# FFN weight tiles: four split slots, two for up tiles and two for down tiles, in place of a ring of three

## The edit

There is a fourth split slot, over the memory that attention uses for `w_t`. In the FFN, up tiles take two slots in turn and down tiles two others, and `free_at` says for each place in the group of six how many tiles TensorE must have begun. Both counts of a down are now given at its first two products, and the products of every down stand in plain order. GpSimd's loop goes by groups of six, in stretches for the stages. Loads, the two raw buffers, and the order of tiles and splits are as they were.

```diff
+SLOTS = 4
+GROUP = 6
+def slot_of(n):
+    layer, m = ffn_place(n)
+    if layer is None:
+        return (n - T_QKV + 2 if n >= T_QKV else n) % RING
+    r = (m - 4) % GROUP if 4 <= m < N_FFN - 2 else m % 4 % 2
+    up, down = ((0, 1), (2, 3)) if layer == 0 else ((1, 2), (0, 3))
+    return up[r % 2] if r < 4 else down[r - 4]
+
+def free_at(n):
+    layer, m = ffn_place(n)
+    if layer is None:
+        return n if n == T_QKV + 1 else n - 1
+    if m < 6:
+        return n
+    if m >= N_FFN - 2:
+        return n - 1
+    return (n - 2, n - 1, n, n, n - 3, n - 4)[(m - 4) % GROUP]
...
-            def split_tile(n, slot, ring, nth):
-                pool.wait_ge(raw_loaded[slot], nth * 16)
-                pool.wait_ge(w_used, n + 1)
+            def split_tile(n, like, i=0, stride=0):
+                raw_n, w = like % RAW, slot_of(like)
+                pool.wait_ge(raw_loaded[raw_n], i * (16 * stride // RAW) + (like // RAW + 1) * 16)
+                pool.wait_ge(w_used, i * stride + (free_at(like) + RING - 1))
                 pool.sem_inc(split_begun, 1)
...
-            def down(tile, ring0, k0, name, trip, slot, group, early_release):
-                order = [(f, kk) for f in range(KC) for kk in range(2)]
-                if early_release:
-                    order[-4:] = [(KC - 2, 0), (KC - 1, 0), (KC - 2, 1), (KC - 1, 1)]
-                release = (KC - 2, 1) if early_release else (KC - 1, 1)
-                for f, kk in order:
+            def down(tile, like, k0, name, trip, slot, group):
+                for f in range(KC):
                     s = (k0 + f + 1) % 2
...
-                                   j == 0 and (f, kk) in (order[0], release))
+                                       f == kk == 0 and j < 2)
...
-                        down(i * 12 + (r0 + 4), r0 + 4, k0 + 4, name, i, n, i * 2 + (g0 + n), n == 1)
+                        down(i * 12 + (r0 + 4), r0 + 4, k0 + 4, name, i, n, i * 2 + (g0 + n))
```

More of the change, by code:

```diff
@@ L48, with ffn_place @@
 N_TILES = T_FFN1 + N_FFN
-RAW, SPLIT = 2, 3
-UNROLL = RAW * SPLIT
+RAW, RING = 2, 3
+SLOTS = 4
+UNROLL = RAW * RING
+GROUP = 6
+def ffn_place(n):
+    for layer, t0 in enumerate((T_FFN0, T_FFN1)):
+        if t0 <= n < t0 + N_FFN:
+            return layer, n - t0
+    return None, n
+def slot_of(n):
[14 more added lines that the diff above has]
+    return (n - 2, n - 1, n, n, n - 3, n - 4)[(m - 4) % GROUP]
 PAIRS = FC // 2
@@ L157, in build @@
         raw = [sb(f"raw{n}", [P, D]) for n in range(RAW)]
-        w_hi = [sb(f"w_hi{n}", [P, D], f32r) for n in range(SPLIT)]
-        w_lo = [sb(f"w_lo{n}", [P, D], f32r) for n in range(SPLIT)]
+        w_hi, w_lo = [], []
+        for n in range(SLOTS):
+            spare_slot = top[0]
+            w_hi.append(sb(f"w_hi{n}", [P, D], f32r))
+            w_lo.append(sb(f"w_lo{n}", [P, D], f32r))
         mean = sb("mean", [P, P])
@@ L205, in build @@
         prod = sb("prod", [P, SEQ])
+        top[0] = spare_slot
         w_t = [sb(f"w_t{n}", [P, 4, P]) for n in range(W_T)]
@@ L335, in _ @@
             sp.dma_start(st_ffn[:, :, :, :], state_ffn).then_inc(state_loaded, 16)
-            early = T_WO + SPLIT + 1
+            early = T_WO + RING + 1
             assert early % UNROLL == 0
@@ L372, in _, with split_tiles @@
         def _(pool):
-            def split_tile(n, slot, ring, nth):
-                pool.wait_ge(raw_loaded[slot], nth * 16)
-                pool.wait_ge(w_used, n + 1)
+            def split_tile(n, like, i=0, stride=0):
+                raw_n, w = like % RAW, slot_of(like)
+                pool.wait_ge(raw_loaded[raw_n], i * (16 * stride // RAW) + (like // RAW + 1) * 16)
+                pool.wait_ge(w_used, i * stride + (free_at(like) + RING - 1))
                 pool.sem_inc(split_begun, 1)
-                nc.gpsimd.tensor_copy(w_hi[ring][:, :], raw[slot][:, :]).then_inc(w_high, 1)
+                nc.gpsimd.tensor_copy(w_hi[w][:, :], raw[raw_n][:, :]).then_inc(w_high, 1)
                 pool.wait_ge(w_high, n + 1)
-                nc.gpsimd.tensor_tensor(w_lo[ring][:, :], raw[slot][:, :], w_hi[ring][:, :].bitcast(f32),
+                nc.gpsimd.tensor_tensor(w_lo[w][:, :], raw[raw_n][:, :], w_hi[w][:, :].bitcast(f32),
                                         ALU.subtract).then_inc(w_split, 1)
[L383 to L388, removed]
+            def split_tiles(t0, count, unroll):
+                with pool.Fori(0, count // unroll) as i:
+                    for n in range(t0, t0 + unroll):
+                        split_tile(i * unroll + n, n, i, unroll)
+                for n in range(t0 + count - count % unroll, t0 + count):
+                    split_tile(n, n)
+            pool.sem_inc(w_used, RING - 1)
+            split_tiles(0, T_FFN0, UNROLL)
+            for t0, after in ((T_FFN0, T_QKV), (T_FFN1, N_TILES)):
+                for n in range(t0, t0 + 4 + GROUP):
+                    split_tile(n, n)
+                split_tiles(t0 + 4 + GROUP, N_FFN - 6 - GROUP, GROUP)
+                for n in range(after - 2, after):
+                    split_tile(n, n)
+                if after == T_QKV:
+                    for n in range(T_QKV, T_QKV + 2):
+                        split_tile(n, n)
+                    split_tiles(T_QKV + 2, T_FFN1 - T_QKV - 2, UNROLL)
             for j in range(TJ):
@@ L439, in tiles_of, with up @@
                     s = (k + 1) % 2
-                    linear(tile0 + k, (tile0 + k) % SPLIT, s, FREE[name][s] + k // 2,
+                    linear(tile0 + k, slot_of(tile0 + k), s, FREE[name][s] + k // 2,
                            h_base if k == 0 else None)
-            def up(tile, ring0, k0, name, trip, h_base=None, norm=None):
+            def up(tile, like, k0, name, trip, h_base=None, norm=None):
                 for n in range(4):
                     s = (k0 + n + 1) % 2
-                    linear(tile + n, (ring0 + n) % SPLIT, s, trip * TRIP_FILLS + (FREE[name][s] + (k0 + n) // 2),
+                    linear(tile + n, slot_of(like + n), s, trip * TRIP_FILLS + (FREE[name][s] + (k0 + n) // 2),
                            h_base if n == 0 else None)
@@ L451, in up @@
                         norm_sum(f"norm{norm}", norm)
-            def down(tile, ring0, k0, name, trip, slot, group, early_release):
-                order = [(f, kk) for f in range(KC) for kk in range(2)]
-                if early_release:
-                    order[-4:] = [(KC - 2, 0), (KC - 1, 0), (KC - 2, 1), (KC - 1, 1)]
-                release = (KC - 2, 1) if early_release else (KC - 1, 1)
-                for f, kk in order:
-                    s = (k0 + f + 1) % 2
[L463 to L473, removed]
-                                   j == 0 and (f, kk) in (order[0], release))
-                    if kk == 1:
-                        mm.then_inc(full[s], 1)
+            def down(tile, like, k0, name, trip, slot, group):
+                for f in range(KC):
+                    s = (k0 + f + 1) % 2
+                    pe.wait_ge(taken[s], trip * TRIP_FILLS + (FREE[name][s] + (k0 + f) // 2 + 1))
+                    for kk in range(2):
+                        if f == 0:
+                            pe.wait_ge(w_split, tile + (RAW + 1 + kk))
+                            pe.wait_ge(a_ready, group * 2 + (3 + kk))
+                        for j in range(TJ):
+                            mm = three(out[s][:, j, 0:TW], slot_of(like + kk), f * P,
+                                       a_hi[:, slot, kk, j * TW:(j + 1) * TW],
+                                       a_lo[:, slot, kk, j * TW:(j + 1) * TW], kk == 0, kk == 1,
+                                       f == kk == 0 and j < 2)
+                    mm.then_inc(full[s], 1)
             def ffn(layer):
@@ L487, in ffn @@
                         up(i * 12 + r0, r0, k0, name, i)
-                        down(i * 12 + (r0 + 4), r0 + 4, k0 + 4, name, i, n, i * 2 + (g0 + n), n == 1)
+                        down(i * 12 + (r0 + 4), r0 + 4, k0 + 4, name, i, n, i * 2 + (g0 + n))
                 last = 4 + 6 * (PAIRS - 1)
-                down(t0 + last, t0 + last, 4 + (4 + KC) * (PAIRS - 1), name, 0, 0, g0 + PAIRS - 1, False)
+                down(t0 + last, t0 + last, 4 + (4 + KC) * (PAIRS - 1), name, 0, 0, g0 + PAIRS - 1)
             pe.wait_ge(made, 1)
@@ L497, in sc_in @@
                     s = (n + 1) % 2
-                    linear(trip * 6 + n, n % SPLIT, s, trip * 3 + (FREE["sc_in"][s] + n // 2),
+                    linear(trip * 6 + n, n % RING, s, trip * 3 + (FREE["sc_in"][s] + n // 2),
                            H_SC_IN if first and n == 0 else None)
@@ L564, in _ @@
                 pe.wait_ge(taken[1], f1 + 1)
-                linear(tile, T_QKV % SPLIT, 0, f0, H_QKV)
-                linear(tile + 1, (T_QKV + 1) % SPLIT, 1, f1)
-                linear(tile + 2, (T_QKV + 2) % SPLIT, 0, f0 + 1, None, first_scores)
+                linear(tile, slot_of(T_QKV), 0, f0, H_QKV)
```

(2 more changed lines are left out.)

## What the kernel has to compute

```python
def conv_ffn(h, prev, w_up, w_dw, b_dw, w_down):   # h: tokens x 1024
    up = h @ w_up                                  # 1024 x (2*2816)
    g, u = jnp.split(up, 2, axis=-1)
    gc, st = causal_dwconv(g, prev, w_dw)
    a = jax.nn.silu(gc + b_dw) * u
    return a @ w_down, st                          # 2816 x 1024

def trunk(...):
    for i in range(2):
        h = rmsnorm(x, norm_mix[i])
        y = short_conv_mixer(h, ...) if i == 0 else sb_mixer(h, ...)
        x = x + y
        h = rmsnorm(x, norm_ffn[i])
        x = x + conv_ffn(h, ...)
```

## Baseline

| | before |
|---|---|
| median of 3 runs | 2895.45 us |
| span of the profiled execution | 2888.1 us |
| TensorE (PE) busy | 2758.9 us (96%) |
| VectorE (DVE) busy | 1417.7 us (49%) |
| GpSimd (POOL) busy | 702.5 us (24%) |
| splits, high halves (L378) | 196, 1054 ns each |
| splits, low halves (L380) | 196, 2477 ns each |
| POOL's waits for TensorE before a split | 2078.8 us, 179 times |
| weight loads | 196 of 512 KB, 3.5 us to landing |

### Profiler output for the unedited kernel

One profiled execution on the slowest core, in us unless ns is written; L12 is line 12 of the kernel. 1 busy time (PEld: TensorE's weight loads), 2 busy tenths in 40 slices (PEclk: granted clock), 3 DMA queues, 4 the chain that ended last, 5 costly groups with the idle time before them and its releaser, 6 DMA issues.

```text
span 2888.1 us, 41048 instructions
## 1 busy us (share of the span) xinstructions
PE 2758.9 (96%) x16774; PEld 2556.4 (89%) x16774; DVE 1417.7 (49%) x1336; ACT 497.0 (17%) x841; POOL 702.5 (24%) x405
## 2 busy tenths in 40 slices
PE   6999999999999999999999999998999999999995
PEld 6999999999999999877777777756999999999995
DVE  6333555545444444764444554443455454444446
ACT  3000121000000001233223333222110000000002
POOL 3333323223232323201111001101233322233221
PEclk8999999999999999999999999999999999999998
DMA  3111111111111111101110001341111111111111
GB/s 129 44 44 47 43 44 44 48 41 44 45 44 45 44 45 47 37 30 37 37 37 29 16 28 37 108 133 51 44 44 44 45 52 45 44 45 44 46 46 60
DMA packets 55888, 140.04 MB, mean 48 GB/s; under 512 B 5202, under 2 KB 25426, under 8 KB 55762
## 3 DMA queue, kind: packets, MB, share of 16 engines
q1 hardware_dynamic: 49186, 122.42, 13.7%
q10 hardware_dynamic: 6576, 15.64, 1.4%
HBM read 124.59 MB, written 13.46 MB: 48 GB/s over the span
## 4 chain that ended last, share of the span: by engine, by line
PE 88%; DVE 6%; issue 3%; ACT 2%; POOL 1%; DMA 0%; DVEq 0%; SPq 0%; ACTq 0%; POOLq 0%
PE bank L404 25%; PE bank L408 24%; PE bank L407 24%; PE bank L545 5%; PE bank L517 4%; PE bank L536 2%; DVE x L1049 1%; DVE y L1039 1%; PE bank L635 1%; PE bank L602 1%; ACT a_hi L667 1%; DVE h_lo L951 1%; PE bank L519 1%; DVE total L961 1%; DVE prod L1137 1%
## 5 line engine op out<-in xcount | busy, mean ns | idle before, releaser
L404 PE MATMUL bank<-h_hi,w_hi 128*128 128x352 f32 x3648 | 1187.7, 326 | 58.7 <-issue 18.2
L408 PE MATMUL bank<-h_hi,w_lo 128*128 128x352 f32 x3648 | 1176.8, 323 | 0.0
L407 PE MATMUL bank<-h_lo,w_hi 128*128 128x352 f32 x3648 | 1176.2, 322 | 0.0
L404 PEld LDWEIGHTS bank<-h_hi,w_hi 128*128 128x128 f32 x3648 | 690.1, 189 | 68.2 <-issue 47.9
L378 POOL CAST w_hi<-raw 128x1024 fp32r<-128x1024 f32 x196 | 206.6, 1054 | 2124.9 <-PE bank L404 2078.8
L407 PEld LDWEIGHTS bank<-h_lo,w_hi 128*128 128x128 f32 x3648 | 691.8, 190 | 0.0
L408 PEld LDWEIGHTS bank<-h_hi,w_lo 128*128 128x128 f32 x3648 | 690.1, 189 | 0.0
L380 POOL TENSOR_TENSOR w_lo<-raw,w_hi 128x1024 fp32r<-128x1024 f32 x196 | 485.6, 2477 | 15.7
L1049 DVE TENSOR_TENSOR x<-x,bank 128x1056 f32<-128x1056 f32 x192 | 238.7, 1251 | 315.3 <-PE bank L408 315.3
L404 PE MATMUL bank<-a_hi,w_hi 128*128 128x352 f32 x1056 | 344.2, 326 | 9.1 <-DVE x L1049 9.1
L408 PE MATMUL bank<-a_hi,w_lo 128*128 128x352 f32 x1056 | 338.7, 321 | 0.0
(11 more groups left out here) (103 smaller groups left out, 1821.6 us busy)
## 6 DMA issues: line engine op xcount, KB each, us to landing
raw<-weights SPq DMA_DIRECT2D x196, 512.0 KB, 3.5
page_k<-cache_k SPq DMA_DIRECT2D x16, 512.0 KB, 6.6
page_v<-cache_v SPq DMA_DIRECT2D x16, 512.0 KB, 6.2
k_out<-k_t ACTq DMA_DIRECT2D x8, 528.0 KB, 2.7
v_out<-v_t ACTq DMA_DIRECT2D x8, 528.0 KB, 2.7
y_out<-y_rows ACTq DMA_DIRECT2D x3, 1408.0 KB, 5.2
x<-x_in ACTq DMA_DIRECT2D x4, 528.0 KB, 8.2
x<-x_in SPq DMA_DIRECT2D x4, 528.0 KB, 10.0
```

Of the source, the lines that this page charges most:

```text
L404: mm = nc.tensor.matmul(o, w_hi[w][:, c0:c0 + P], hi, start=first, stop=False)
L407: nc.tensor.matmul(o, w_hi[w][:, c0:c0 + P], lo, start=False, stop=False)
L408: return nc.tensor.matmul(o, w_lo[w][:, c0:c0 + P], hi, start=False, stop=last)
```

## On the chip

The kernel needs nearly the same time, 0.26% more.

The changed kernel takes 2906.35 us (median of 11 runs, 2893.28 to 2910.5), the kernel before, beside it, 2895.45 (11 runs): ratio 1.0026, 95% interval 1.0015 to 1.0037. It is slower by a quarter of a per cent, some 7.5 us, where 22 us less were forecast. (All ratios here are estimates from all runs of both kernels, with their interval, and not quotients of the medians shown; here the medians lie 10.9 us apart, and the interval of the ratio is 4.3 to 10.7 us.) The profiled execution has a span of 2902.6 us against 2888.1.

The account below looks back on a forecast made before the run. TensorE was taken to set the time. Layer 0's boundaries (22.8 us) and the swapped order (about 5) would save; allowing for a somewhat longer fetch in layer 0, 22 us off gave 2873 us, range 2863 to 2892.

Parts of the forecast that it names:

- both up tiles behind a down would be split by shortly after its start: FFN loop: their successors' weight loads would then land long before the trip boundary, leaving it without a weight load.
- the gap at layer 0's trip boundary: Layer 0's FFN loop: TensorE stands still 4.18 us until 745.09, read as instructions fetched again beside 512 KB of weights.
- 22.8 us of the sum of some 28: Layer 0's four boundaries, 6.9 us each, come to layer 1's 1.2: 4 x (6.9 - 1.2) = 22.8 us off.
- the swapped order of the last four products: FFN downs: it makes TensorE wait briefly for VectorE; removing it saves an estimated half of 1.2 at eight boundaries, about 5.
- the fourth slot by itself: FFN splits: GpSimd needs far less per split than TensorE per tile, so early starts buy nothing inside a group.
- A gap of the same kind appearing in layer 1 (2918 us): Layer 1's FFN boundaries: the new program gives them layer 0's gap, adding 4 x 5.7 = 22.8 us; no separate chance.
- the gap simply stays (2890 us): Layer 0's FFN boundaries: the gap remains after the change and only some 5 us go; no separate chance given.
- the gap may belong to how the loop's code lies: FFN trip boundary: code position causes the gap, so the new program could add 22.8 us in layer 1; no separate chance.

## Looking back

### Why the prediction was wrong

**The main cause of the loss.** The change moves the signal that releases the split at the start of each down from the down's first matmul to its fourth: the tile that is now split there, the second up tile behind a down, needs both counts of that down, and the second count comes with the second block of tokens. The split starts 0.98 us behind the first matmul in place of 0.49. GpSimd's split and VectorE's `a_lo` (the low half of the activations, a subtraction of two SBUF tensors) don't run side by side: in both kernels `a_lo` ends 1.1 us after the split. So it takes 2.98 us in place of 2.53, VectorE reaches its first addition to `x` later, and TensorE's wait for that, one in each of 20 downs, goes from 9.1 to 17.4 us in all. That is 8.3 us, and the ratio of 1.0026 is 7.5. It was shown from both sides. With the release alone put back to the first matmul, the changed kernel took 2892.43 us beside 2893.36 of the kernel before (0.9998), with 8.8 us in these waits. With the count alone moved to the fourth matmul, the kernel before took 2903.39 (1.0037) and waited 18.1 us. With the split moved away from the down's start altogether, `a_lo` took 1.26 us, and the changed kernel 2882.94 us, 0.9956 of the time before.

The Trainium skill has the mechanism on its page "SBUF — State Buffer", section "SBUF: two separate sides": VectorE and GpSimd share a port pair by an exclusive lock, and an operation of VectorE with two SBUF inputs contends with a GpSimd operation that reads SBUF; the one that starts later waits out the whole of the other. The trace agrees: 1.26 us alone, and an end 1.10 to 1.12 us behind the split's end otherwise. The prediction said that both up tiles behind a down would be split by shortly after its start, and gave that moment no price: it looked at the splits only as suppliers of weights, where they are far off the path, and not at what they hold up while they run.

**That the gap at layer 0's trip boundary is the loop's code fetched again beside 512 KB of weights, and goes when the load goes.** This step failed, and it carried 22.8 us of the sum of some 28 from which the forecast took 22. The change did take the load away: from 597 to 603 us the DMA engines moved two packets, of instructions. The gap stayed, at 3.45 us there and 15.0 us in four boundaries (16.2 before), and a boundary still cost 6.6 us with the clock at its lower level behind it (6.9 before). The load and the gap had only stood at the same time: both follow from the end of a trip, and in the kernel before the gap began 1.1 us ahead of the load's issue (740.91 and 742.03). The first half of the inference, that code is fetched, was right. With 28 idle instructions ahead of the loop, and the weight load left as it was, the boundary's cost fell to 1.0 us, no instruction packet moved over four boundaries (35 before), and the kernel took 2874.66 us beside 2893.36 (0.9933). What decides is where the loop's code lies, which the change did not aim at; one shift was tried, so which places are good is open.

On this the Trainium skill's page "Runtime: NRT & Kernel Launch", section "Instruction fetch mechanics", says that an engine's instruction memory is refilled in blocks of 16 KiB, that TensorE's holds 2,048 instructions, and that a taken branch to a target outside the current window of two pages forces a fetch before execution goes on. The trace agrees with a stall at such a jump, with packets of 16 KB (35 of them 0.57 MB). It does not agree with the same section's sentence that the memory is only two lines: in the kernel with the idle instructions, trips of 864 matmuls, each with a weight load, 1,728 instructions of these two kinds, ran with no fetch, which fits the 2,048.

**That the swapped order of the last four products costs half of 1.2 us at eight boundaries, about 5 us in all.** No such gain came. The changed kernel with only its release put back has the plain order and stands at 0.9998 of the time before (0.9988 to 1.0008); layer 1's boundaries kept gaps of 0.7 to 1.1 us there (0.6 to 1.1 before). The half of the 1.2 was an estimate with no row of its own behind it.

**That the fourth slot by itself makes weights ready that were ready already.** Right: at 0.9998 everything but the place of the release is together worth nothing that the runs can tell from zero, and TensorE's waits for splits (1.1 us in all before) had next to nothing to give.

**The other outcomes that were named.** A gap of the same kind appearing in layer 1 (2918 us) did not come: its boundary half trip took 71.03 us (70.62 before). That the gap simply stays (2890 us) did come true, but the 5 us that were to go all the same did not go. The thought that the gap may belong to how the loop's code lies was near the cause, but it stood only as a danger for layer 1. The way in which the time did rise, a split moved onto VectorE's work, was not among the rivals, and the range ended at 2892, below the median measured.

### What to carry to other kernels

When a change moves the moment at which an idle engine works, look in the timeline at what the engine that shares its port does at that moment, and follow that one to the bottleneck: half a microsecond in a release was worth more than a whole extra buffer. A transfer that stands inside a gap need not be its cause; look first at whether the gap began before the transfer was issued, compare a gap of the same kind without the transfer, and ask what else happens there each time. For gaps with no releaser at a loop's jump, count the instruction packets, and try the same loop a few instructions further on before changing the data flow.

### What the runs showed of the hardware

- 28 instructions ahead of a loop were worth 18.7 us of 2893: the loop of layer 0 was fetched again in each trip before (35 instruction packets over four boundaries), and not at all afterwards from its second trip on.
- At a loop's jump back, TensorE stood still 3.4 to 4.6 us where two instruction packets fell at the jump, and 0.6 to 1.3 us where one did, in all 40 such gaps of five traces (three of the short ones ended with a wait for a split).
- VectorE's subtraction of two SBUF tensors of 128 x 1056 took 1.26 us alone and 2.98 us in the place shown beside a split on GpSimd; the split's second half took 2.39 to 2.42 us there, whether `a_lo` took 2.50, 2.53 or 2.98 us.
- At layer 0's boundaries a gap of 3.45 us was followed by TensorE's lower clock level (1.2 of 2.4 GHz), seen as a mean of 0.58 in the next window; with the gap gone, the granted clock was 1.00 across the same boundary.
